# Unread TensorE products in a LayerNorm, and cache copies spread anew, in a two-layer decoder step

### Which function is being tuned?

```
# layer 0: gated convolution
h = x @ w_in;  a, gl, z = split(h, 3)
u = a * sigmoid(gl)
c = layer_norm(causal_depthwise_conv(concat(buf, u), width 31) + dw_b)
x = layer_norm(ALPHA * x + (silu(c) * silu(z)) @ w_out)
# layer 1: gated dilated attention, groups (window, dilation) = (128, 1), (512, 4), (2048, 16)
h = x @ w_in                     # q, k, v of each group, and z
for each group: k_ctx = concat(cache_k, k); v_ctx = concat(cache_v, v)
                new cache = last `window` rows of k_ctx, v_ctx
                o_g, lse_g = windowed softmax attention
o = sum_g softmax(lse)_g * o_g
x = layer_norm(ALPHA * x + (o * silu(z)) @ w_out)
```

### Which lines change?

After `stats(1)` TensorE makes 24 products of 128x512 elements into a bank that nobody reads; GpSimd's memsets of layer 1 and two mask loads wait for the last of them. The copies of the caches are placed anew: in the convolution stage one per unit up to unit 11 instead of up to two, none in the LayerNorm instead of four, three among places 1 to 9 of layer 1 instead of six at 1 to 11, and thirteen at places 55 to 83. The selection of the new keys is two products instead of four for each of its four steps, and the gather of the sample's outputs two instead of eight. The subtractions that form the low half of the gated outputs come at the start of place 79 on VectorE instead of near its end. The loads of the last LayerNorm's vectors are issued at place 82, ahead of the last copy.

```diff
-COPY_AT = {n: 1 + (n % 2 or n >= 8) for n in range(4, U_Z0)} | {n: 1 for n in range(U_Z0, U_OUT0)} \
+COPY_AT = {n: 1 + (n >= 12) for n in range(4, U_Z0)} | {n: 1 for n in range(U_Z0, U_OUT0)} \
     | {n: n % 2 for n in range(U_OUT0, U_L1)}
-LN_COPIES = 4
-COPY1_AT = {1, 3, 5, 7, 9, 11}
+COPY1_AT = {1, 5, 9, 55, 57, 59, 61, 70, 73, 76, 77, 78, 79, 80, 81, 83}
...
+WARM = 24
...
+GB_AT = 82
...
             load_unit(U_L1 + LAND + 2)
-            copy_next(LN_COPIES // 2)
             load_unit(U_L1 + LAND + 3)
-            copy_next(LN_COPIES // 2)
             load_unit(U_L1 + LAND + 4)
...
-            for r in range(SLOTS):
+            for r in range(ALL):
                 while ahead < UNITS and (PREV[ahead] is None or PREV[ahead] - U_L1 <= r + (0 if PREV[ahead] in STRIP_UNITS else 2)):
                     load_unit(ahead)
                     ahead += 1
+                if r == GB_AT:
+                    sp.wait_ge(s_done, HEADS)
+                    for i, name in enumerate(("norm_g", "norm_b")):
+                        sp.dma_start(gb[0:NOS, i, :, :].rearrange("p k n -> p (k n)"), d[name].to_broadcast([NOS, D])).then_inc(gb_in, 16)
                 if r in COPY1_AT:
                     copy_next(1)
                 if r == 0:
                     sp.wait_ge(y_lo_done, KC)
                     sp.wait_ge(own_done, 2)
+                    sp.wait_ge(warmed, 1)
...
             stats(1)
 
+            for _ in range(WARM):
+                mm = pe.matmul(B[3][:, :], x_hi[:, 0, 0:P], x_hi[:, 1, 0:512], start=True, stop=True)
+            mm.then_inc(warmed, 1)
...
                 if b[0] == "k":
-                    for f in range(4):
-                        mm = pe.matmul(out[:, f * NQ:(f + 1) * NQ], strips[:, i % 2, (f % 2) * P:(f % 2 + 1) * P],
-                                       sel[:, f // 2, :], start=True, stop=True)
+                    for e in range(2):
+                        new = out[:, 0:4 * NQ].rearrange("p (c e q) -> p c e q", c=2, e=2)[:, :, e, :]
+                        mm = pe.matmul(new, strips[:, i % 2, e * P:(e + 1) * P], sel[:, :, :], start=True, stop=True)
...
-                for j in range(KC):
-                    mm = pe.matmul(B[3][:, j * NQ:(j + 1) * NQ], so_own[:, (j % 2) * P:(j % 2 + 1) * P], pick[:, j // 2, :],
-                                   start=True, stop=True)
+                for par in range(2):
+                    out = B[3][:, 0:KC * NQ].rearrange("p (j c q) -> p j c q", j=4, c=2)[:, :, par, :]
+                    mm = pe.matmul(out, so_own[:, par * P:(par + 1) * P], pick[:, :, :], start=True, stop=True)
...
             for r in range(ALL):
                 if r >= 2:
                     lo(U_L1 + r + AHEAD1 - 1)
+                if r == PICK_AT + 1:
+                    sample_low(0)
+                    low_outputs(0)
+                    low_outputs(1)
                 if r in STEP_AT:
                     take(STEP_AT[r])
...
-                if r == PICK_AT + 1:
-                    sample_low(0)
-                    low_outputs(0)
-                    low_outputs(1)
```

More of the change, by code:

```diff
@@ L344, in build @@
         own_done = sem("own_done")
+        warmed = sem("warmed")
         evac = sem("evac")
@@ L620, in _ @@
             copy_next(len(COPIES))
-            sp.wait_ge(s_done, HEADS)
-            for i, name in enumerate(("norm_g", "norm_b")):
-                sp.dma_start(gb[0:NOS, i, :, :].rearrange("p k n -> p (k n)"), d[name].to_broadcast([NOS, D])).then_inc(gb_in, 16)
             for half in range(2):
@@ L1191, in _ @@
             pool.wait_ge(own_done, 2)
+            pool.wait_ge(warmed, 1)
             pool.wait_ge(y_lo_done, KC)
```

### Where does the old version spend its time?

How to read it: one execution, slowest core, us unless ns; L and a number is a source line. 1 busy time by engine, 2 the same in 40 slices (tenths; PEclk the granted TensorE clock), 3 DMA queues, 4 the chain that set the end, 5 groups by cost and what they waited for, 6 DMA issues and landing times.

```text
span 514.1 us, 9053 instructions; the slowest of 8 cores (499.6 to 514.1 us)
## 1 busy us (share of the span) xinstructions
PE 464.7 (90%) x3587; PEld 363.3 (71%) x3587; DVE 364.1 (71%) x701; ACT 203.3 (40%) x272; POOL 2.5 (0%) x11
## 2 busy tenths in 40 slices
PE   2999798999999989939999679999999999999992
PEld 2999588888888989917775348856568766656571
DVE  3489968978896887897564678466675566567474
ACT  4451022202325665457333364353542333433263
POOL 0000000000000000001000000000000000000000
PEclk9999999999999999968999999999999999999797
DMA  8996999999988699999999999988977378867210
GB/s 233 305 292 140 269 227 281 230 246 275 252 236 212 183 249 242 240 273 223 249 238 251 304 274 303 338 279 272 337 213 276 115 242 292 282 146 275 78 57 29
DMA packets 34253, 121.58 MB, mean 237 GB/s; under 512 B 6676, under 2 KB 9364, under 8 KB 31844
## 3 DMA queue, kind: packets, MB, share of 16 engines
q1 hardware_dynamic: 34212, 121.02, 82.0%
HBM read 106.20 MB, written 27.34 MB: 260 GB/s over the span
## 4 chain that ended last, share of the span: by engine, by line
PE 73%; DMA 11%; DVE 8%; issue 3%; ACT 3%; SPq 1%; DVEq 0%; ACTq 0%
PE pair L645 37%; PE pair L653 14%; DMA landing<-w_units 9%; PE pair L669 6%; PE pair L793 4%; PE pair L901 2%; DVE w_lo L1202 2%; PE pair L929 2%; DMA u_rep<-u_in 2%; PE pair L912 1%; PE pair L903 1%; PE pair L846 1%; DVE acc L1253 1%; ACT w_hi L1031 1%; PE pair L864 1%
## 5 line engine op out<-in xcount | busy, mean ns | idle before, releaser
L1202 DVE TENSOR_TENSOR w_lo<-landing,w_hi 128x1024 fp32r<-128x1024 f32 x120 | 145.4, 1218 | 41.5 <-ACT w_hi L1031 41.3
L1031 ACT ACTIVATE w_hi<-landing 128x1024 fp32r<-128x1024 f32 x120 | 125.8, 1055 | 108.5 <-PE pair L645 50.4
L645 PE MATMUL pair<-w_hi,y_hi 128*128 128x512 f32 (+2 forms) x176 | 75.2, 427 | 13.3 <-DVE y_lo L1202 6.7
L645 PE MATMUL pair<-w_hi,y_lo 128*128 128x512 f32 (+2 forms) x176 | 70.7, 402 | 0.0
L645 PE MATMUL pair<-w_lo,y_hi 128*128 128x512 f32 (+2 forms) x176 | 70.7, 402 | 0.0
L653 PE MATMUL pair<-x_hi,w_hi 128*128 128x260 f32 x256 | 53.7, 292 | 10.0 <-DVE x_lo L1202 9.9
L1253 DVE SCALAR_TENSOR_TENSOR acc<-u_in,vec_sb,acc 128x358 f32<-128x358 f32 (+1 forms) x160 | 57.5, 440 | 0.0
L645 PEld LDWEIGHTS pair<-w_hi,y_hi 128*128 128x128 f32 (+2 forms) x176 | 30.9, 176 | 35.3 <-issue 16.0
L653 PE MATMUL pair<-x_lo,w_hi 128*128 128x260 f32 x256 | 52.5, 287 | 0.8 <-issue 0.8
L653 PE MATMUL pair<-x_hi,w_lo 128*128 128x260 f32 x256 | 52.4, 287 | 0.0
L653 PEld LDWEIGHTS pair<-x_hi,w_hi 128*128 128x128 f32 x256 | 40.6, 194 | 11.3 <-issue 10.6
(11 more groups left out here) (175 smaller groups left out, 638.1 us busy)
## 6 DMA issues: line engine op xcount, KB each, us to landing
landing<-w_units SPq DMA_DIRECT2D x120, 512.0 KB, 7.4
kept<-cache SPq DMA_DIRECT2D x36, 480.0 KB, 11.8
u_rep<-u_in SPq DMA_DIRECT2D x32, 283.0 KB, 10.9
tiles<-k_pieces SPq DMA_DIRECT2D x6, 1024.0 KB, 9.0
tiles<-v_pieces SPq DMA_DIRECT2D x6, 1024.0 KB, 8.0
kept<-cache SPq DMA_DIRECT2D x8, 504.0 KB, 13.6
u_in<-xu SPq DMA_DIRECT2D x4, 580.0 KB, 10.0
res<-xy SPq DMA_DIRECT2D x1, 1536.0 KB, 17.3
```

Source lines behind the costliest of these rows:

```text
L645: mm = pe.matmul(out, *ops, start=first and q == 0, stop=last and q == 2)
L1031: act.activation(w_hi[:, n % RING, :], land(n), ACT.Copy).then_inc(hi_done, 1)
L1202: return dve.tensor_tensor(out, x, hi_.bitcast(F32), ALU.subtract)
```

### How long did it take before?

| | |
|---|---|
| median of 3 runs | 516.9 us (515.99 to 521.62) |
| profiled execution | 515.87 us, span of its slowest core (core 1) 514.1 us |
| spans of the 8 cores | 499.6 to 514.1 us |
| TensorE busy | 464.7 us, 90% of the span |
| VectorE, ScalarE busy | 364.1 us, 203.3 us |
| chain that ended last | PE 73%, DMA 11%, DVE 8%, issue 3%, ACT 3% |
| DMA | 121.58 MB, mean 237 GB/s |
| cache copies | 44 of 480 to 504 KB, median 11.8 us from issue to landing (36 of them), 13.6 us (8) |
| mean granted TensorE clock | 0.970 to 0.977 over the cores |

### What did the forecast say?

TensorE was taken to bound nearly every stretch, but not where the change acts most, amid waits for weight landings. 7 + 1 + 2 + 2.5 + 1 - 1 = 12.5 us off 516.9 gave 504.5 us, range 498 to 511.5.

### Faster or slower?

The kernel now needs 3.5% less time.

| | before | after |
|---|---|---|
| median | 516.44 us (6 runs, 510.59 to 560.33) | 501.53 us (6 runs, 495.51 to 508.53) |
| ratio to before | | 0.9653, 95% interval 0.9574 to 0.9733 |
| profiled execution, its slowest core | 515.87 us, core 1, span 514.1 us | 497.0 us, core 3, span 495.2 us |
| spans of the 8 cores | 499.6 to 514.1 us | 489.8 to 495.2 us |
| mean granted TensorE clock | 0.970 to 0.977 | 0.985 to 0.992 |

A forecast was written before the change was run, and what follows sets the result against it.

The forecast's parts named there:

- The seven copies around the start of layer 1: LayerNorm and first twelve units of layer 1: seven 480 KB copies fewer, about 12 us of DMA; 7 us of idle TensorE back.
- the unread products: LayerNorm before layer 1, where TensorE's clock is 0.50: 24 unread products gain 1 us, partly lost in the DMA wait behind.
- The six copies of the convolution stage: Convolution stage, 80 to 140 us: six copies go, and 2 of 4.0 us of idle TensorE are counted as gain.
- the way to a slower kernel: Unread products at low clock (10.3 us) hold layer up 3.6 us, landings and last units late: 520 us; over 1% slower: 0.04.
- The small products: End of the kernel: gather of 1.74 us shrinks to a quarter, four selections of 0.79 us to half, together 2.5 us.
- The low half: End of the kernel: half of the 2.2 us that TensorE waits for mid_lo goes, counted as 1 us.
- The late copies: Copies moved late in the kernel, where the DMA share is 0.14 to 0.86: charged as a loss of 1 us.

### Why was the prediction right?

The kernel was forecast 12.5 us faster, at 504.5 us within 498 to 511.5; it took 501.53 us, a ratio of 0.9653 (0.9574 to 0.9733). The way and the main cause were right. That the number came so close is partly luck: the six runs took 495.5 to 497.0 us or 506.1 to 508.5, and 501.53 is the middle between the two groups. The ratio rests on 495.8 us against 513.6, a gain of 17.8 us and not 12.5, and 495.8 lies below the range.

**The main cause: fewer cache copies compete with the weights where TensorE lives from hand to mouth.** The prediction read this off the trace: three weight landings of 12.88, 15.84 and 9.65 us in the chain of waits, with the DMA engines at 0.94 to 0.99 and TensorE idle for 9.0 us of 260 to 320. The changed kernel with all copies put back where they were took 505.7 us instead of 495.8, a loss of 9.9 us and over half of the gain; its landings were 12.66, 17.51 and 10.12 us again. Weight units issued between 225 and 300 us land 7.4 to 8.8 us after their issue (medians of the eight cores), against 9.9 to 12.5 before and 10.5 to 12.9 with the copies put back. The Trainium skill, "DMA: Bandwidth & Descriptors", section "Issuing engines are not separate DMA queues", says that all DMAs run on the same 16 engines and interleave there. The trace agrees, as a 480 KB copy and a replicated input both land in about half the time (11.8 to 6.7 us, 10.9 to 5.6 us) once there are fewer of the former among the loads.

**The seven copies around the start of layer 1, forecast at 7 us.** With these copies put back and the convolution's left thinned, the stretch from the first transpose of layer 1 (place 2) to its first key product (place 33) takes 76.5 us against 70.2: 6.3 us. Right in mechanism and size. From the kernel before to the changed one this stretch fell by 4.3 us and the one before it, from the LayerNorm's sums, by 2.4; core by core the two together fell from 94.8 to 88.6 us, 6.2 us, where the sum has 8 with the unread products' 1.

**The six copies of the convolution stage, forecast at 2 us.** This term was the hardest to size. What the copies held up there was the landing of the convolution's replicated inputs, for which TensorE waited up to 3.8 us before and at most 1.8 after. The stage is 4.7 us longer with all copies back, and moving these alone gained 4.5 us (505.7 to 501.2 us). But an earlier arrival at layer 1 is partly lost in its landings: reaching the LayerNorm's sums 5.4 us earlier left place 33 only 2.6 us earlier. With the later copies moved and these put back, the kernel took 495.5 us, no more than the full change. Their worth on top of the others lies between nothing, by those times, and 3.4 us, by place 33 of two traces from one chip; 2 lies inside and is not shown.

**The unread products, forecast at 1 us, "partly lost in the DMA wait".** They lift the clock from 0.50 to 1.00 by the start of layer 1 and bring place 2 forward by 2.2 us, twice what was forecast; without them the kernel took 496.5 us against 495.8, a difference within the scatter of its runs. How much is lost in the DMA wait depends on the copies. Where they stand as before, all of it is: from the sums to place 33 the kernel with the unread products takes 94.9 us and the kernel before 94.8. With the copies moved, that way takes 88.6 us, or 87.8 in a kernel that differs only behind place 33, against 90.0 without the unread products: 1.4 to 2.2 us are kept, by one trace of each. The Trainium skill, "TensorE: Matmul & The Clock Gate", section "What's actually happening", describes the low clock as the default that activity releases. The trace agrees: 0.50 after TensorE had stood still in the LayerNorm, and 1.00 by 220 us with the 24 products in it. That they would run at the low clock throughout (10.3 us) and hold the layer up was the way to a slower kernel; they took 6.82 us, as the clock rose under them, and ended 0.63 us before their successor was released.

**The small products, forecast at 2.5 us, were undersized.** With eight products for the gather and four for each selection the kernel took 499.4 us, 3.6 more (3.6 to 4.5 from place 33 to the end, by the traces). The prediction's own parts, three quarters of a gather of 1.74 us and half of four selections of 0.79, give 2.9 us and not 2.5; by durations the runs show 3.1, of which 2.2 lie in places 53 to 81 and 0.9 in places 33 to 53. What the sum left out is the clock: on five of eight cores it fell to 0.50 right behind the narrow products of the gather, for 1.6 us more on four of them and 4.6 us more on one. The kernel before shows the same on three cores, its slowest among them (granted clock 0.73 at 475 to 480 us). The prediction had a granted clock of 0.80 for 480 to 490 us before it and put nothing in its sum for getting it back.

**The low half, forecast at 1 us.** Put back, it lengthens places 53 to 81 by 1.3 us (two waits, 2.2 us, against one of 1.0). In the kernel before, the clock fell behind that wait on six of eight cores (stage 113.4 us in the median, 111.8 on the two cores without a fall); in the changed kernel with the low half back it fell on one. That suggests that the wait is most costly when the narrow products stand ahead of it; no run puts back these two alone, and the copies differ as well. The two parts together give 5.1 us, forecast at 3.5.

**The late copies, charged with 1 us, cost nothing.** Places 53 to 81 take 108.3 us with thirteen of them and 108.2 us with none.

So the sum was near for the early stages and short for the late ones. Up to place 33 the runs show 4.1 + 6.2 = 10.3 us where it has 2 + 7 + 1 = 10; behind it 5.1 us where it has 2.5 + 1 - 1 = 2.5, as it left out the clock and charged the late copies. The rest is the spread of the cores: by the medians the span fell by 15.3 us, and the slowest core, which sets the time, stood 6.7 us above the median core before and 3.1 us after. No term of the sum stands for that.

### What carries over to other kernels?

Bulk transfers that nobody waits for belong where TensorE is the limit, not in the quietest code: find the stages whose chain of waits holds landings, and empty these first. A gain ahead of such a stage is worth only what the landings behind it leave: the lifted clock gained nothing while the copies stood among them, and 1.4 to 2.2 us once they were gone. So cost it at the far end of that stage, and clear the stage first. And narrow products can cost more than their durations, when the clock falls behind them: read the granted clock of the stretch that follows.

### What did the runs show that was not expected?

The granted clock fell to 0.50 on a TensorE that the trace shows busy without a gap. With the gather as 16 instructions of 8 columns it fell right behind them, or in their last microsecond, on five of eight cores (0.52 over 460 to 465 us on one of them, with 5.00 of 5.00 us busy); with 4 instructions of 32 columns it fell there on none. The four selections differed too, but the last of them lies some 36 us ahead, and the clock was 1.00 from there to the gather. Whether it falls varies from core to core in one execution, and why it falls stays open. So a busy share near 1 does not say that the clock stays up.

An earlier arrival is not kept through a stage bound by DMA, but neither is a late one paid in full: 2.5 us later at the sums came to 0.9 us at place 33 in one comparison, and 4.1 to 3.4 us in another. The landings even out a different part each time, and one number for it would be a guess.
